# State-space stage: 32 narrow products in place of four products, a copy and eight transposes

## The chip, the cores and the metric

The kernel runs on one core of a Trainium2 chip. The time is that of the device for one execution, in microseconds (us); times inside an execution count from the start of its profiled span. Engines are TensorE (PE; its weight loads are listed apart as PEld), VectorE (DVE), ScalarE (ACT), GpSimd (POOL) and SyncE (SP), which issues most DMAs.

## The reference, cut to what matters

The program is one layer of a residual trunk on 2048 tokens of 1024 channels: a projection, three mixers (pooling, differential attention, a state-space mixer), gates, an output projection, then a mixture of experts. The change lies in the state-space mixer, which is, per group of 16 channels and 64 complex states:

```python
ar, ai = mag * jnp.cos(li * dt), mag * jnp.sin(li * dt)     # one complex number a per state
bur = jnp.einsum('bsgc,gpc->bsgp', ug, bbr)                  # inputs, 16 channels to 64 states
bui = jnp.einsum('bsgc,gpc->bsgp', ug, bbi)
_, _, xr, xi = lax.associative_scan(combine, (a_r, a_i, bur, bui), axis=1)   # x[t] = a x[t-1] + b u[t]
y = (jnp.einsum('bsgp,gcp->bsgc', xr, c_re) - jnp.einsum('bsgp,gcp->bsgc', xi, c_im))
```

The gates, whose matmuls are mixed into this stage, are `h @ gate_w + gate_b` with 3072 output columns.

## The kernel before, in words

Real and imaginary parts of 64 states stand on the 128 partitions. The 2048 tokens are cut into 256 pieces of SL = 8 tokens, so that 8 x 16 = 128 numbers per piece and group form a partition dimension. The 16 groups are worked through in four turns (TURNS) of GU = 4 groups. In a turn:

- VectorE makes E (`by_power`): for each of the four groups 8 x 16 columns, a power of a times B, with the power falling from 7 to 0 along the 8 (128 states by 128).
- TensorE transposes E into `bank[2]` (L1031), and VectorE copies that to M1 (L1299), which carries the inputs of a piece into its last state.
- The answer inside a piece is a triangular 128x128 matrix TT per group, made of C times a power of a times B. Before the change it is made in two steps. Four products (L1035) with a zero-padded c1 as weights add up K, 64 rows (4 groups x 16 outputs) by 128, in `bank[3]`; VectorE copies it to K (L1301), whose other 128 columns are zero; eight transposes (L1043) of windows of K that are shifted by 16 columns put the matrix in `bank[3]`; VectorE copies it, regrouped, to TT (L1303).
- Products with M1 (L1052) give the pieces' states; a scan of eight levels follows, in which VectorE makes R (L1313) from ScalarE's RJ (L1147), TensorE multiplies by it (L1064), and VectorE adds (L1320). Then L1073 and L1075 form the outputs with TT and M2.

The gate projection fills TensorE in between: `GateFill.group(pe, n)` is three 128x512 matmuls (L747 to L749) of unit n // 8; a unit has eight groups. Its result is taken from the bank by ScalarE (`out`, L733), and after odd units ScalarE also casts the next weights (`higher`, L719), from which GpSimd makes the low halves (`lower`, L726). All engines work their own instructions strictly in program order and meet at semaphores. The order is written out by hand: in a turn eight groups stand before the transposes of E, four between the products and the transposes of K, 32 in the scan and four behind it. Two semaphores matter: `u_copied` counts ScalarE's copies of u (to `ucp`, in the space of ycT) and of c1, two a turn; `k_made`, `k_copied` and `k_summed` link the two steps for TT.

Ahead of the turns TensorE does eight units of gates (units 0 to 7), and ScalarE puts the first copy of u (L1128) before it takes unit 7's result.

Of the kernel before, what the change touches and what calls it, by code (L numbers as in the profile page):

```python
# [22 lines left out]
P = 128  # L23
# [19 lines left out]
SL = 8  # L43
# [826 lines left out]
def stage_ssm(nc, g, uc, ycT, last, ahead, tiles, h_hi, h_lo):  # L870
# [4 lines left out]
    GU = 4  # L875
    LEVELS = (SC - 1).bit_length()
    with Stage(nc, "ssm") as s:
        UY = s.sb("UY", [P, 2, GROUPS, SL * 16])
        B1, B2 = s.sb("B1", [P, GROUPS, 16]), s.sb("B2", [P, GROUPS, 16])
        C1, C2 = s.sb("C1", [P, GROUPS, 16]), s.sb("C2", [P, GROUPS, 16])  # L880
# [7 lines left out]
        prev = s.sb("prev", [P, 2, GROUPS, SL])  # L888
# [1 line left out]
        ap = s.sb("ap", [P, 2, LEVELS, GROUPS])  # L890
        t = [s.sb(f"t{i}", [P, GROUPS]) for i in range(6)]
        dcol, glu, yc_hi, yc_lo = last["dcol"], last["glu"], last["yc_hi"], last["yc_lo"]
        E = s.sb("E", [P, GU, SL, 16])
        Et = s.sb("Et", [P, GU, SL, 16])
        M2 = s.sb("M2", [P, GU, SL, 16])
        c1 = s.sb("c1", [P, GU * 80])
        c1_own = c1[:].rearrange("p (g n) -> p g n", n=80)[:, :, 0:16]
        M1 = s.sb("M1", [P, GU, P])
        TT = s.sb("TT", [P, GU, P])
        X = s.sb("X", [P, GU, SC + 1])  # L900
# [5 lines left out]
        U = U.rearrange("p (b n) -> p b n", b=GU)  # L906
        apt = s.sb("apt", [P, 2, LEVELS, GU])
        ycp = s.sb("ycp", [P, 2, 4, P])
        K = s.sb("K", [GU * 16, 2 * P])
        bank = [s.ps(f"bank{i}", [P, 512]) for i in range(6)]  # L910
        names = ("small dve_done act_done exped exped2 wrapped sined turned placed c_turned ready "
                 "e_ready u_copied u_turned u_placed m_turned m_placed k_made k_copied k_summed k_placed v_summed v_placed "
                 "rj_ready r_ready stepped scanned y_summed y_placed m2_ready y_turned skipped squared "
                 "gated gelued glued opened y_high y_split set_up").split()
        q = {n: s.sem(n) for n in names}
# [6 lines left out]
        with nc.Block() as block:  # L922
# [68 lines left out]
            def _(pe):  # L991
# [25 lines left out]
                for tn in range(TURNS):  # L1017
                    ident = const(g, "ident")
                    base = (8 + 6 * tn) * KD
                    pe.wait_ge(q["u_copied"], 2 * tn + 1)  # L1020
                    for b in range(2):
                        for gi in (2 * b, 2 * b + 1):
                            for f in range(2):
                                at = (gi % 2) * SC + f * P
                                mm = pe.transpose(bank[b][:, at:at + P], ucp[:, f, gi, :], ident)
                        mm.then_inc(q["u_turned"], 1)
                    for done in range(8):
                        fill.group(pe, base + done)
                    pe.wait_ge(q["e_ready"], tn + 1)
                    for gi in range(GU):  # L1030
                        mm = pe.transpose(bank[2][:, gi * P:(gi + 1) * P], E[:, gi].rearrange("p s c -> p (s c)"), ident)  # L1031
                    mm.then_inc(q["m_turned"], 1)
                    pe.wait_ge(q["u_copied"], 2 * tn + 2)
                    for gi in range(GU):
                        mm = pe.matmul(bank[3][0:GU * 16, 0:P], c1[:, gi * 64:(gi + 1) * 64], E[:, gi].rearrange("p s c -> p (s c)"),  # L1035
                                       start=gi == 0, stop=gi == GU - 1)
                    mm.then_inc(q["k_made"], 1)
                    for done in range(8, 12):
                        fill.group(pe, base + done)

                    pe.wait_ge(q["k_copied"], tn + 1)
                    for i in range(SL):
                        mm = pe.transpose(bank[3][:, i * 64:(i + 1) * 64], K[:, (SL - 1 - i) * 16:(SL - 1 - i) * 16 + P],  # L1043
                                          ident[0:GU * 16, 0:GU * 16])
                    mm.then_inc(q["k_summed"], 1)
                    pe.wait_ge(q["m_placed"], tn + 1)
                    if tn:
                        pe.wait_ge(q["y_placed"], 2 * tn)
                    for b in range(2):
                        pe.wait_ge(q["u_placed"], 2 * tn + b + 1)  # L1050
                        for gi in (2 * b, 2 * b + 1):
                            mm = pe.matmul(bank[4 + b][:, (gi % 2) * SC:(gi % 2 + 1) * SC], M1[:, gi, :], U[:, gi, :], start=True, stop=True)  # L1052
                        mm.then_inc(q["v_summed"], 1)
                    pe.wait_ge(q["k_placed"], tn + 1)
                    for lv in range(LEVELS):
                        by = 1 << lv
                        for b in range(2):
                            for done in range(12 + 4 * lv + 2 * b, 14 + 4 * lv + 2 * b):
                                fill.group(pe, base + done)
                            pe.wait_ge(q["scanned"], (2 * LEVELS + 2) * tn + 2 * lv + b + 1)  # L1060
                            for gi in (2 * b, 2 * b + 1):
                                pe.wait_ge(q["r_ready"], GU * (LEVELS * tn + lv) + gi + 1)
                                at = (gi % 2) * SC
                                mm = pe.matmul(bank[(lv % 2) * 2 + b][:, at:at + SC - by], R[:, lv % 2, gi, :],  # L1064
                                               X[:, gi, 1:1 + SC - by], start=True, stop=True)
                            mm.then_inc(q["stepped"], 1)
                    for done in range(12 + 4 * LEVELS, 6 * KD):
                        fill.group(pe, base + done)
                    pe.wait_ge(q["scanned"], (2 * LEVELS + 2) * (tn + 1))
                    for f in range(2):  # L1070
                        for gi in range(GU):
                            to = bank[4 + f][:, gi * P:(gi + 1) * P]
                            pe.matmul(to, U[:, gi, f * P:(f + 1) * P], TT[:, gi, :], start=True, stop=False)  # L1073

                            mm = pe.matmul(to, X[:, gi, f * P:(f + 1) * P], M2[:, gi].rearrange("p i c -> p (i c)"),  # L1075
                                           start=False, stop=True)
                        mm.then_inc(q["y_summed"], 1)
# [26 lines left out]
            def _(act):  # L1104
# [18 lines left out]
                nc.scalar.activation(t[3][:], t[1][:], ACT.Sin).then_inc(q["sined"], 1)  # L1123
                nc.scalar.activation(t[5][:], t[4][:], ACT.Sin, scale=-1.0, bias=half_pi[:]).then_inc(q["sined"], 1)
                for u in range(1, 8):
                    if u == 7:
                        act.wait_ge(q["placed"], 8)
                        nc.scalar.copy(ucp[:], UY[:, :, 0:GU, :]).then_inc(q["u_copied"], 1)  # L1128
                    fill.out(act, u)

                for tn in range(TURNS):
                    mine = slice(tn * GU, (tn + 1) * GU)
                    if tn == 0:
                        act.wait_ge(q["set_up"], 1)
                        nc.scalar.copy(c1_own, C1[:, mine, :]).then_inc(q["u_copied"], 1)
                    for b in range(2):
                        act.wait_ge(q["u_turned"], 2 * tn + b + 1)
                        nc.scalar.copy(U[:, 2 * b:2 * b + 2, :].rearrange("p g n -> p (g n)"), bank[b][:]).then_inc(q["u_placed"], 1)
# [10 lines left out]
                    if tn + 1 < TURNS:  # L1149
                        after = slice((tn + 1) * GU, (tn + 2) * GU)  # L1150
                        act.wait_ge(q["u_turned"], 2 * tn + 2)
                        nc.scalar.copy(ucp[:], UY[:, :, after, :]).then_inc(q["u_copied"], 1)
                        act.wait_ge(q["k_made"], tn + 1)
                        nc.scalar.copy(c1_own, C1[:, after, :]).then_inc(q["u_copied"], 1)
                    fill.out(act, 12 + 6 * tn)
                    fill.out(act, 13 + 6 * tn)
                    for f in range(2):
# [45 lines left out]
            def _(dve):  # L1203
                link = Chain(dve, q["dve_done"])
                tt, ts = nc.vector.tensor_tensor, nc.vector.tensor_scalar
                link(nc.vector.memset(half_pi[:], math.pi / 2))
                link(nc.vector.memset(X[:], 0.0))
                link(nc.vector.memset(c1[:], 0.0))
                link(nc.vector.memset(K[:], 0.0))
                dve.wait_ge(q["c_turned"], 1)  # L1210
                link(nc.vector.tensor_copy(lrli[:].rearrange("p a b -> p (a b)"), bank[4][:, 0:32]))
                lr, li = lrli[:, 0, :], lrli[:, 1, :]
# [62 lines left out]
                for tn in range(TURNS):  # L1275
# [10 lines left out]
                        tt(out, out, tmp, ALU.add).then_inc(sem, 1)  # L1286
                    if tn:
                        dve.wait_ge(q["m2_ready"], tn)
                        dve.wait_ge(q["k_made"], tn)
                    by_power(E[:], Et[:], prev, B1, B2, q["e_ready"])  # L1290
                    if tn:
                        dve.wait_ge(q["rj_ready"], GU * LEVELS * tn)
                        dve.wait_ge(q["r_ready"], GU * LEVELS * tn)
# [3 lines left out]
                    by_power(M2[:], Et[:], pfwd, C1, C2, q["m2_ready"])  # L1297
                    dve.wait_ge(q["m_turned"], tn + 1)
                    nc.vector.tensor_copy(M1[:].rearrange("p g n -> p (g n)"), bank[2][:]).then_inc(q["m_placed"], 1)  # L1299
                    dve.wait_ge(q["k_made"], tn + 1)  # L1300
                    nc.vector.tensor_copy(K[:, 0:P], bank[3][0:GU * 16, 0:P]).then_inc(q["k_copied"], 1)  # L1301
                    dve.wait_ge(q["k_summed"], tn + 1)
                    nc.vector.tensor_copy(TT[:].rearrange("p g (i c) -> p g i c", c=16),  # L1303
                                          bank[3][:].rearrange("p (i g c) -> p g i c", i=SL, c=16)).then_inc(q["k_placed"], 1)
                    for b in range(2):
                        dve.wait_ge(q["v_summed"], 2 * tn + b + 1)
                        nc.vector.tensor_copy(X[:, 2 * b:2 * b + 2, 1:], bank[4 + b][:].rearrange("p (g n) -> p g n", g=2)).then_inc(q["scanned"], 1)
# [1801 lines left out]
```

## Time and profile before

| | us |
|---|---|
| median of three runs | 2866.51 (2866.28 to 2870.37) |
| profiled execution, its own time | 2870.37 |
| span of the profiled execution | 2868.5 |
| TensorE busy in the span | 2717.7 (95%) |
| VectorE busy | 1959.8 (68%) |
| ScalarE busy | 1511.4 (53%) |
| state-space stage, turns and what follows them | 1150 to 1480 of the span |

The mean granted TensorE clock of the execution is 0.977 of full speed, 2.4 GHz; the views give it per stretch, and its other level is 0.50 (1.2 GHz). "Busy" of a group counts overlapping instructions once. A matmul's own duration is longer than the distance to the next one, because matmuls overlap; the distance is what a stream of them costs. In a row, L is the line of the kernel file, xN the number of records, "idle" the time that the engine stood still just before, and after the arrow what ended it.

### The profile page before, as it was taken

How to read it: one execution, taken by the hardware profiler on the slowest of the kernel's cores; microseconds unless marked ns; L12 is line 12 of the kernel's file. 1: busy time of each engine (PE TensorE's matmuls, PEld its weight loads, DVE VectorE, ACT ScalarE, POOL GpSimd, SP SyncE). 2: the span in 40 equal slices, each digit the busy share in tenths (PEclk: the TensorE clock that was granted, in tenths of full speed). 3: DMA queues.
4: the chain of work that ended last, by engine and by line, in shares of the span. 5: the costliest groups of instructions: out<-in, count | busy, mean ns of one | idle time of the engine just before them, and what ended most of it. 6: DMA issues, size and time to landing. Idle time of an engine off the chain costs nothing. (4 is left out here: it accounts for less than half of the span.)

```text
span 2868.5 us, 41607 instructions
## 1 busy us (share of the span) xinstructions
PE 2717.7 (95%) x13546; PEld 2186.5 (76%) x13547; DVE 1959.8 (68%) x3202; ACT 1511.4 (53%) x2409; POOL 394.5 (14%) x287
## 2 busy tenths in 40 slices
PE   6999999999999997999989999978999999999996
PEld 5777887787778785888767878857777777777774
DVE  6754765646565565754557653458999999999984
ACT  4414664656566663333334431225777777777763
POOL 2101220000000001111100001111222232222211
PEclk8999999999999998999999999988999999999998
DMA  6475324141313227211268984438989989777884
GB/s 243 144 256 191 110 103 168 37 152 35 129 60 129 71 95 252 77 58 57 67 238 330 352 305 169 175 132 306 330 279 316 372 299 300 256 232 231 289 268 122
DMA packets 287583, 554.79 MB, mean 193 GB/s; under 512 B 28748, under 2 KB 95564, under 8 KB 285144
## 3 DMA queue, kind: packets, MB, share of 16 engines
q1 hardware_dynamic: 269048, 492.06, 48.0%
q0 software_dynamic: 14400, 52.44, 7.4%
q10 hardware_dynamic: 4000, 8.53, 0.9%
q8 instruction: 80, 1.31, 0.2%
q14 instruction: 55, 0.45, 0.1%
HBM read 418.21 MB, written 143.15 MB: 196 GB/s over the span
## 5 line engine op out<-in xcount | busy, mean ns | idle before, releaser
L2765 DVE TENSOR_TENSOR moe_w_lo<-moe_W,moe_w_hi 128x1024 fp32r<-128x1024 f32 x384 | 452.4, 1220 | 16.9 <-ACT moe_w_hi L2685 16.2
L2685 ACT CAST moe_w_hi<-moe_W 128x1024 fp32r (+1 forms) x384 | 398.8, 1053 | 98.8 <-PE moe_yb L2629 31.5
L1667 PE MATMUL project_bank<-h_lo,w_hi 128*128 128x512 f32 x512 | 200.8, 392 | 0.0
L355 PE MATMUL att_bank<-h_hi,w_hi 128*128 128x512 f32 x384 | 168.5, 439 | 7.5 <-PEq L141 4.2
L448 ACT ACTIVATE att_S<-att_S,att_nm,q_scale 128x128 f32<-128x128 f32 (+15 forms) x128 | 165.8, 1297 | 4.5 <-DVE att_nm L565 4.0
L2601 PE MATMUL moe_h1b<-moe_w_hi,moe_xT_hi 128*128 128x512 f32 x384 | 156.4, 407 | 4.8 <-DVE moe_xT_lo L2781 4.8
L556 DVE TENSOR_SCALAR_CACHE_REDUCE att_S<-att_bank 128x512 f32<-128x512 f32 x192 | 122.3, 687 | 54.4 <-PE att_bank L322 54.4
L726 POOL TENSOR_TENSOR w_lo<-w_raw,w_hi 128x1024 fp32r<-128x1024 f32 x15 | 38.5, 2564 | 830.4 <-ACT w_hi L719 830.4
L2603 PE MATMUL moe_h1b<-moe_w_hi,moe_xT_lo 128*128 128x512 f32 x384 | 151.6, 395 | 0.0
L357 PE MATMUL att_bank<-h_hi,w_lo 128*128 128x512 f32 x384 | 151.5, 394 | 0.0
L356 PE MATMUL att_bank<-h_lo,w_hi 128*128 128x512 f32 x384 | 151.1, 394 | 0.0
L2602 PE MATMUL moe_h1b<-moe_w_lo,moe_xT_hi 128*128 128x512 f32 x384 | 151.0, 393 | 0.0
L2601 PE MATMUL moe_h3b<-moe_w_hi,moe_xT_hi 128*128 128x512 f32 x384 | 149.6, 390 | 1.1 <-DVE moe_w_lo L2765 1.1
L343 PEld LDWEIGHTS att_bank<-att_val,att_aT 128*128 128x128 f32 x1088 | 136.6, 191 | 18.0 <-ACT att_aT L456 10.0
L2603 PE MATMUL moe_h3b<-moe_w_hi,moe_xT_lo 128*128 128x512 f32 x384 | 149.5, 389 | 0.0
L2602 PE MATMUL moe_h3b<-moe_w_lo,moe_xT_hi 128*128 128x512 f32 x384 | 149.4, 389 | 0.0
L343 PE MATMUL att_bank<-att_val,att_aT 128*128 128x128 f32 x1088 | 145.1, 278 | 3.3 <-ACT att_aT L456 3.3
L456 ACT COPY att_aT<-att_bank 128x512 f32<-128x512 f32 (+3 forms) x160 | 82.5, 518 | 92.8 <-PE att_bank L332 92.3
L2770 DVE TENSOR_TENSOR moe_w_lo<-moe_W,moe_w_hi 128x1024 fp32r<-128x1024 f32 x96 | 117.3, 1222 | 15.8 <-issue 8.2
L322 PE MATMUL att_bank<-shared 64*128 64x512 f32 (+2 forms) x960 | 121.2, 380 | 2.3 <-DVE att_S L556 2.3
L733 ACT ACTIVATE gate_out<-ssm_gate_bank,gate_bias 128x512 f32<-128x512 f32 x42 | 28.9, 688 | 171.3 <-PE ssm_gate_bank L749 169.1
L2959 POOL DMA_INDIRECT acc<-moe_y,moe_to_row x44 | 90.0, 2045 | 202.4 <-DVE moe_y L2816 200.7
(522 smaller groups left out, 7085.9 us busy)
## 6 DMA issues: line engine op xcount, KB each, us to landing
moe_W<-in_moe_w SPq DMA_DIRECT2D x96, 2048.0 KB
w_raw<-in_gate_w SPq DMA_DIRECT2D x48, 512.0 KB, 3.8
out_sg<-gateT SPq DMA_DIRECT2D x32, 768.0 KB, 6.6
gateT<-att_gates SPq DMA_DIRECT2D x48, 256.0 KB, 2.0
gateT<-gate_out SPq DMA_DIRECT2D x48, 256.0 KB, 2.1
early<-in_ada_w SPq DMA_DIRECT2D x8, 1024.0 KB, 12.8
project_spare<-in_x SPq DMA_DIRECT2D x16, 512.0 KB, 6.2
zT<-project_oz SPq DMA_DIRECT2D x32, 256.0 KB, 3.4
```

The lines of the kernel that those rows point to most:

```text
L343: mm = pe.matmul(bank[6][:, 0:P], aT[:, n % 2, j, :], val[:, 4 * c + j, :], start=4 * c + j == 0, stop=4 * c + j == i)
L355: pe.matmul(bank[7][:], w_hi[b][:, k, :], h_hi[:, k, at], start=k == 0, stop=False)
L356: pe.matmul(bank[7][:], w_hi[b][:, k, :], h_lo[:, k, at], start=False, stop=False)
L357: mm = pe.matmul(bank[7][:], w_lo[b][:, k, :], h_hi[:, k, at], start=False, stop=k == KD - 1)
L448: nc.scalar.activation(S[:, at, m, :n], S[:, at, m, :n], ACT.Exp, bias=nm[:, at, m:m + 1], scale=g["q_scale"][:, item // NT, item % NT, m: ...
L556: nc.vector.tensor_scalar(to, frm, 1.0, None, ALU.mult, ALU.max, accum_out=mx[:, at, m, c:c + 1]).then_inc(q["evacuated"], 1)
L1667: pe.matmul(bank[n % 4][:], w_hi[b][:, k, :], low[:, k, at512(tb)], start=False, stop=False)
L2601: pe.matmul(to[:], xT_hi[:, k, :], w_hi[:, at, part], start=k == 0, stop=False)
L2602: pe.matmul(to[:], xT_hi[:, k, :], w_lo[:, at, part], start=False, stop=False)
L2603: mm = pe.matmul(to[:], xT_lo[:, k, :], w_hi[:, at, part], start=False, stop=k == KD - 1)
L2685: nc.scalar.copy(w_hi[:, slot(p, first), :], raw(at, p)).then_inc(q["w13_high"], 1)
L2765: nc.vector.tensor_tensor(w_lo[:, own, :], raw(at, p), w_hi[:, own, :].bitcast(F32), ALU.subtract).then_inc(q["w1_low" if p < 4 else "w3_l ...
```

## The change

E gets room for 16 instead of 8 blocks of 16 columns per group, the second eight of them zero. A window of E that starts 0 to 7 blocks in, shifted into the zeros, is then itself the stationary operand of a product with the 16 columns of c1, and 32 such products (four groups by eight windows, 16 columns each) put TT's matrix straight into `bank[3]`. K, its copy, its transposes and the semaphores `k_made` and `k_copied` are gone; c1 is compact, and its next copy and the next E wait for `k_summed`. The four gate groups that stood behind the four products now stand ahead of the new ones. On ScalarE the first copy of u moves from before the result of unit 7 to behind it.

```diff
-        E = s.sb("E", [P, GU, SL, 16])
+        E = s.sb("E", [P, GU, 2 * SL, 16])
-        c1 = s.sb("c1", [P, GU * 80])
-        c1_own = c1[:].rearrange("p (g n) -> p g n", n=80)[:, :, 0:16]
+        c1 = s.sb("c1", [P, GU, 16])
-        K = s.sb("K", [GU * 16, 2 * P])
...
                     mm.then_inc(q["m_turned"], 1)
+                    for done in range(8, 12):
+                        fill.group(pe, base + done)
+
                     pe.wait_ge(q["u_copied"], 2 * tn + 2)
                     for gi in range(GU):
-                        mm = pe.matmul(bank[3][0:GU * 16, 0:P], c1[:, gi * 64:(gi + 1) * 64], E[:, gi].rearrange("p s c -> p (s c)"),
-                                       start=gi == 0, stop=gi == GU - 1)
-                    mm.then_inc(q["k_made"], 1)
-                    for done in range(8, 12):
-                        fill.group(pe, base + done)
-
-                    pe.wait_ge(q["k_copied"], tn + 1)
-                    for i in range(SL):
-                        mm = pe.transpose(bank[3][:, i * 64:(i + 1) * 64], K[:, (SL - 1 - i) * 16:(SL - 1 - i) * 16 + P],
-                                          ident[0:GU * 16, 0:GU * 16])
+                        for i in range(SL):
+                            at = gi * P + i * 16
+                            mm = pe.matmul(bank[3][:, at:at + 16], E[:, gi, SL - 1 - i:2 * SL - 1 - i, :].rearrange("p s c -> p (s c)"),
+                                           c1[:, gi, :], start=True, stop=True)
                     mm.then_inc(q["k_summed"], 1)
...
                 for u in range(1, 8):
-                    if u == 7:
-                        act.wait_ge(q["placed"], 8)
-                        nc.scalar.copy(ucp[:], UY[:, :, 0:GU, :]).then_inc(q["u_copied"], 1)
                     fill.out(act, u)
 
                 for tn in range(TURNS):
                     mine = slice(tn * GU, (tn + 1) * GU)
                     if tn == 0:
+                        act.wait_ge(q["placed"], 8)
+                        nc.scalar.copy(ucp[:], UY[:, :, mine, :]).then_inc(q["u_copied"], 1)
                         act.wait_ge(q["set_up"], 1)
-                        nc.scalar.copy(c1_own, C1[:, mine, :]).then_inc(q["u_copied"], 1)
+                        nc.scalar.copy(c1[:], C1[:, mine, :]).then_inc(q["u_copied"], 1)
...
-                        act.wait_ge(q["k_made"], tn + 1)
-                        nc.scalar.copy(c1_own, C1[:, after, :]).then_inc(q["u_copied"], 1)
+                        act.wait_ge(q["k_summed"], tn + 1)
+                        nc.scalar.copy(c1[:], C1[:, after, :]).then_inc(q["u_copied"], 1)
...
+                link(nc.vector.memset(E[:], 0.0))
                 link(nc.vector.memset(X[:], 0.0))
-                link(nc.vector.memset(c1[:], 0.0))
-                link(nc.vector.memset(K[:], 0.0))
...
-                        dve.wait_ge(q["k_made"], tn)
-                    by_power(E[:], Et[:], prev, B1, B2, q["e_ready"])
+                        dve.wait_ge(q["k_summed"], tn)
+                    by_power(E[:, :, 0:SL, :], Et[:], prev, B1, B2, q["e_ready"])
...
-                    dve.wait_ge(q["k_made"], tn + 1)
-                    nc.vector.tensor_copy(K[:, 0:P], bank[3][0:GU * 16, 0:P]).then_inc(q["k_copied"], 1)
                     dve.wait_ge(q["k_summed"], tn + 1)
-                    nc.vector.tensor_copy(TT[:].rearrange("p g (i c) -> p g i c", c=16),
-                                          bank[3][:].rearrange("p (i g c) -> p g i c", i=SL, c=16)).then_inc(q["k_placed"], 1)
+                    nc.vector.tensor_copy(TT[:].rearrange("p g n -> p (g n)"), bank[3][:]).then_inc(q["k_placed"], 1)
```

TensorE's program in the first turn, from the last gate matmul ahead of the transposes of E to the products with M1, before the change (in a row: line, operation, output and inputs, shape of the output, how many):

```order
L749 MATMUL ssm_gate_bank<-shared,w_lo 128x512
L1031 MATMUL ssm_bank<-consts,ssm_E 128x128 x4
L1035 MATMUL ssm_bank<-ssm_E,ssm_c 64x128 x4
L747 MATMUL ssm_gate_bank<-late_hi,w_hi 128x512
...
L749 MATMUL ssm_gate_bank<-late_hi,w_lo 128x512
L1043 MATMUL ssm_bank<-consts,ssm_K 128x64 x8
L1052 MATMUL ssm_bank<-ycT,ssm_M 128x256 x4
```

The same place in the changed kernel, whose line numbers are a few lower:

```order
L749 MATMUL ssm_gate_bank<-shared,w_lo 128x512
L1029 MATMUL ssm_bank<-consts,ssm_E 128x128 x4
L747 MATMUL ssm_gate_bank<-late_hi,w_hi 128x512
...
L749 MATMUL ssm_gate_bank<-late_hi,w_lo 128x512
L1038 MATMUL ssm_bank<-ssm_c,ssm_E 128x16 x32
L1047 MATMUL ssm_bank<-ycT,ssm_M 128x256 x4
```

Twelve gate matmuls (four groups) stand at the dots and around them in both; the two sorts of K work around them have become one block of 32 behind them.

ScalarE's program at the end of the first eight gate units and the start of turn 0, before the change (ycT<-ssm_UY is the copy of u, gate_out the result of a gate unit, gw_hi the cast of the next weights):

```order
L733 ACTIVATE gate_out<-ssm_gate_bank,gate_bias 128x512
L1128 COPY ycT<-ssm_UY 128x1024
L733 ACTIVATE gate_out<-ssm_gate_bank,gate_bias 128x512
L719 CAST gw_hi<-w_raw 128x1024
L1135 COPY ssm_c<-ssm_C 128x4x16
L1138 COPY ycT<-ssm_bank 128x512 x2
```

And in the changed kernel:

```order
L733 ACTIVATE gate_out<-ssm_gate_bank,gate_bias 128x512 x2
L719 CAST gw_hi<-w_raw 128x1024
L1127 COPY ycT<-ssm_UY 128x1024
L1129 COPY ssm_c<-ssm_C 128x64
L1132 COPY ycT<-ssm_bank 128x512 x2
```

The copy of u has moved behind the result of unit 7 and the cast that belongs to it.

## Rows read from the trace of the kernel before

**Rows 1.** Busy time of each engine (records) in one stretch.

```profile
core 0: us, PE busy (x) PEld busy (x) DVE busy (x) ACT busy (x) POOL busy (x), PEclk, DMA share, GB/s
1150.00:1480.00 330.00, 321.01 (x1547) 262.20 (x1546) 194.15 (x418) 116.63 (x264) 46.65 (x19) 1.00 0.26 88
```

**Rows 2.** Waits, 1150 to 1480: total us, times, longest.

```profile
DVE ssm_M L1299 <- PE ssm_bank L1031: 13.6, 4, 4.1
DVE ssm_TT L1303 <- PE ssm_bank L1043: 13.3, 4, 3.3
...
PE ssm_bank L1064 <- DVE ycT L1313: 7.4, 8, 1.6
```

**Rows 3.** Timeline of TensorE, first turn: start, length, what.

```profile
1193.05 0.60 PE L1031 MATMUL ssm_bank<-consts,ssm_E 128*128 128x128 f32 x4
1193.58 1.09 PE L1035 MATMUL ssm_bank<-ssm_E,ssm_c 128*64 128x128 f32 x8
1194.60 0.50 PE L747 MATMUL ssm_gate_bank<-late_hi,w_hi 128*128 128x512 f32 x1
...
1197.55 0.71 PE L1043 MATMUL ssm_bank<-consts,ssm_K 64*128 64x64 f32 x8
1198.19 1.99 PE L1052 MATMUL ssm_bank<-ycT,ssm_M 128*128 128x256 f32 x8
```

**Rows 4.** Timeline of VectorE, same place.

```profile
1193.69 0.69 DVE L1299 COPY ssm_M<-ssm_bank 128x512 f32<-128x512 f32 x1 [1.39 <-PE ssm_bank L1031]
...
1198.30 0.69 DVE L1303 COPY ssm_TT<-ssm_bank 128x512 f32<-128x512 f32 x1 [3.30 <-PE ssm_bank L1043]
```

**Rows 5.** Groups of matmuls, whole span: count, busy us, mean ns.

```profile
L343 PE MATMUL att_bank<-att_val,att_aT 128*128 128x128 f32 x1088 | 145.1, 278 | 3.3 <-ACT att_aT L456 3.3
L1636 PE MATMUL project_bank<-consts,project_spare 128*128 128x2 f32 x128 | 15.1, 240 | 0.0
```

**Rows 6.** Busy times as in rows 1, around the end of L1692.

```profile
37.31:40.72 3.41, 3.41 (x31) 3.32 (x30) 0.00 (x0) 0.00 (x0) 0.00 (x0) 1.00 0.69 228
40.72:43.36 2.64, 0.00 (x1) 0.03 (x1) 2.29 (x4) 2.06 (x5) 0.00 (x0) 0.50 0.52 137
```

**Rows 7.** Timeline of TensorE, start of the program.

```profile
6.95 3.57 PE L1682 MATMUL project_bank<-project_one,project_o_hi 1*128 1x1 f32 x16 [6.95 <-DMA project_oz<-in_norm_g]
...
13.79 3.55 PE L1682 MATMUL project_bank<-project_one,project_oz 1*128 1x1 f32 x16
...
33.42 3.67 PE L1653 MATMUL project_bank<-consts,project_spare 128*128 128x128 f32 x16 [4.99 <-DVE project_spare L1848]
36.89 3.83 PE L1692 MATMUL project_bank<-consts,early 128*128 128x1 f32 x32
```

**Rows 8.** Busy times as in rows 1, of rests and what follows.

```profile
28.43:30.48 2.05, 0.00 (x0) 0.00 (x0) 1.19 (x1) 1.43 (x4) 0.00 (x0) 1.00 0.95 385
...
1076.70:1081.80 5.10, 0.01 (x1) 0.00 (x0) 0.00 (x0) 0.69 (x1) 0.00 (x0) 1.00 0.81 301
...
1146.60:1150.00 3.40, 3.40 (x11) 2.81 (x12) 2.35 (x15) 1.91 (x4) 0.00 (x0) 0.51 0.43 134
...
1208.10:1211.50 3.40, 3.38 (x15) 2.89 (x16) 1.58 (x4) 0.99 (x3) 0.00 (x0) 1.00 0.56 157
```

**Rows 9.** Timelines of TensorE and ScalarE ahead of the first turn.

```profile
1186.70 1.03 PE L1025 MATMUL ssm_bank<-consts,ycT 128*128 128x128 f32 x8
...
1182.05 1.04 ACT L1128 COPY ycT<-ssm_UY 128x1024 f32<-128x1024 f32 x1
1186.90 0.69 ACT L733 ACTIVATE gate_out<-ssm_gate_bank,gate_bias 128x512 f32<-128x512 f32 x1 [3.81 <-PE ssm_gate_bank L749]
1187.49 1.04 ACT L719 CAST gw_hi<-w_raw 128x1024 fp32r<-128x1024 f32 x1
1188.43 0.24 ACT L1135 COPY ssm_c<-ssm_C 128x64 f32<-128x64 f32 x1
```

**Rows 10.** Timeline of VectorE, start of the stage.

```profile
1146.67 0.19 DVE L1211 COPY ssm_lrli<-ssm_bank 128x32 f32<-128x32 f32 x1 [10.97 <-PE ssm_bank L1007]
```

More of the change, by code:

```diff
@@ L908, in stage_ssm @@
         ycp = s.sb("ycp", [P, 2, 4, P])
-        K = s.sb("K", [GU * 16, 2 * P])
         bank = [s.ps(f"bank{i}", [P, 512]) for i in range(6)]
         names = ("small dve_done act_done exped exped2 wrapped sined turned placed c_turned ready "
-                 "e_ready u_copied u_turned u_placed m_turned m_placed k_made k_copied k_summed k_placed v_summed v_placed "
+                 "e_ready u_copied u_turned u_placed m_turned m_placed k_summed k_placed v_summed v_placed "
                  "rj_ready r_ready stepped scanned y_summed y_placed m2_ready y_turned skipped squared "
@@ L1030, in _ @@
                     for gi in range(GU):
-                        mm = pe.transpose(bank[2][:, gi * P:(gi + 1) * P], E[:, gi].rearrange("p s c -> p (s c)"), ident)
+                        mm = pe.transpose(bank[2][:, gi * P:(gi + 1) * P], E[:, gi, 0:SL, :].rearrange("p s c -> p (s c)"), ident)
                     mm.then_inc(q["m_turned"], 1)
+                    for done in range(8, 12):
+                        fill.group(pe, base + done)
                     pe.wait_ge(q["u_copied"], 2 * tn + 2)
                     for gi in range(GU):
-                        mm = pe.matmul(bank[3][0:GU * 16, 0:P], c1[:, gi * 64:(gi + 1) * 64], E[:, gi].rearrange("p s c -> p (s c)"),
-                                       start=gi == 0, stop=gi == GU - 1)
-                    mm.then_inc(q["k_made"], 1)
-                    for done in range(8, 12):
-                        fill.group(pe, base + done)
-                    pe.wait_ge(q["k_copied"], tn + 1)
-                    for i in range(SL):
-                        mm = pe.transpose(bank[3][:, i * 64:(i + 1) * 64], K[:, (SL - 1 - i) * 16:(SL - 1 - i) * 16 + P],
-                                          ident[0:GU * 16, 0:GU * 16])
+                        for i in range(SL):
+                            at = gi * P + i * 16
+                            mm = pe.matmul(bank[3][:, at:at + 16], E[:, gi, SL - 1 - i:2 * SL - 1 - i, :].rearrange("p s c -> p (s c)"),
+                                           c1[:, gi, :], start=True, stop=True)
                     mm.then_inc(q["k_summed"], 1)
```

## Prediction

> **What bounds the kernel now.** I read the busy times of the state-space stage first, then the waits in it, then the timeline of its first turn. From 1150 to 1480 us, where all four turns lie, TensorE is busy 321.0 of 330 us at a granted clock of 1.00 [rows 1]; of the 9 us that are left, 7.4 are waits for VectorE inside the scan [rows 2]. The gate matmuls fill every other hole. VectorE is busy 194 us there and waits for TensorE at every place the change touches: 13.6 us before the copy of M1 and 13.3 us before the copy of TT, both over four turns [rows 2]. So a microsecond more or less in TensorE's row moves the end of the stage by a microsecond, and a wait of TensorE that is new costs its full length. What is taken off VectorE here gives nothing. The stages behind it start after a barrier of all engines, so they move with it.
>
> **What goes, per turn.** In a turn TensorE issues the four products for K at 1193.58 and is at the next gate matmul at 1194.60, and it issues the eight small transposes at 1197.55 and is at the next matmul at 1198.19 [rows 3]. That is 1.02 + 0.64 = 1.66 us of TensorE's row. The copy of K leaves VectorE, which then waits 3.30 us for the transposes anyway [rows 4]: worth nothing. The copy of TT now reads its bank straight through; the copy of M1, which does so already, takes the same 0.69 us as TT's strided one [rows 4], so that is worth nothing either.
>
> **What comes, per turn.** 32 matmuls in fp32, each with its own 128x128 window of E to load and 16 columns to stream. An fp32 product has two records in this trace: the four written for L1035 in a turn show as x8 [rows 3]. (The eight transposes of L1043 show as x8 as well, one each.) So each turn gets 64 records, and the question is their spacing. No row has 16 columns, so I bound it. From below: one column. In the full-clock part of the L1692 block 31 matmul records and 30 loads fill 3.41 us, 0.112 us each [rows 6]; as a group, with its tails, the two-column kind takes 15.1/128 = 0.118 us [rows 5]. From above: 128 columns, 145.1/1088 = 0.133 us [rows 5]. Going from one column to 128 adds a fifth, so it is the load that is paid, and 16 columns lie by the lower end: I take 0.112, and 64 x 0.112 = 7.2 us at full clock; 0.133 would be 8.5.
>
> **The clock in that block.** This is the step that decides the size. Two stretches show what TensorE's clock does when the engine is never idle but streams next to nothing. First, 48 records of one column on one row run from 6.95 to 17.3 us without a hole and keep a spacing of (13.79 - 6.95)/32 = 0.214 us to the end [rows 7]; one-column loads and matmuls at full clock take 0.112, so this is the half-speed spacing, and 10.4 us of such work did not bring the clock up. Transposes of 128 columns, which start at half speed at 33.42 with 3.67/16 = 0.23 us each [rows 7], do bring it up: it is 1.00 from 37.31 [rows 6]. Second, L1692 itself: from 37.31 to 40.72 TensorE is busy 3.41 of 3.41 us with one-column matmuls, and in the stretch that begins at 40.72 the clock is 0.50, although the engine has only just stopped [rows 6]. In both, small matmuls behave like rest. The new block is longer than this one and has no larger matmul in it, so I expect the clock to fall inside it in each of the four turns.
>
> When it falls, from rows on rest: after 28.43 the clock stays 1.00 for 2.05 us of rest and then falls, so that the transposes at 33.42 start slow (two more stretches, from 52.27 and 212.7 us, are alike), and after 1076.7 it stays 1.00 for 5.1 us [rows 8]. I take 3.5 us, between the ends 2.05 and 5.1. By then 3.5/0.112 = 31 records are done, and 33 follow at 0.214, 7.1 us: the block lasts 10.6 us. With a fall after 2.05 us: 18 records, then 46 x 0.214, in all 11.9 us. With 5.1 us: 45, then 19, in all 9.2 us. Behind the block the low clock goes on into the matmuls of L1052 and the gates. A low stretch with TensorE at work holds 3.40 us of busy time [rows 8] (one more, from 112.4 us, is alike), and half of it is lost, 1.7 us; part of such a stretch lies already in the block's own sum, so I take 1.1, between 0.7 and 1.7. Per turn 10.6 + 1.1 - 1.66 = 10.0 us, and 40.2 us for four turns. Ends: 9.2 + 0.7 - 1.66 = 8.2 (33 us) and 11.9 + 1.7 - 1.66 = 11.9 (48 us).
>
> The Trainium skill (TensorE: Matmul & The Clock Gate, "HAM oscillation — how this bites in real kernels") puts the risk in gaps between bursts of matmuls, in which TensorE waits. By that rule a block without a gap would keep its full clock: 7.2 - 1.66 = 5.5 us per turn, the rival B below. The 3.41 us of L1692, busy throughout, speak against it.
>
> **The move on ScalarE.** The first copy of u stood before the seventh gate result; it now stands behind it and behind the cast of the next weights. Before, it ran at 1182.05, under gate matmuls, and TensorE could start the transposes of u at 1186.70, right after its last gate matmul. Now ScalarE first waits for that last gate matmul, as it does at 1186.90, then does L733 and L719, free at 1188.43, and only then the copy, 1.04 us [rows 9]. TensorE waits in order for it, with all its gate work queued behind: it starts at about 1189.5 instead of 1186.70, 2.8 us late, once. Nothing covers that. A rest of 2.05 us was followed by half clock; the rests of 1.6 us in the scan [rows 2] were not, the clock is 1.00 behind the first of them, from 1208.1 [rows 8]; so this one most likely brings a low stretch of its own, at most 1.7 us and with its chance 1.4 us more. Sum of the move: 4.2 us, between 2.8 and 4.5. For the copy of c1, now behind the products, ScalarE is late in the turn at both places and waits for neither.
>
> **The rest.** The zeroing of E replaces that of c1 and K, ahead of a wait of 10.97 us [rows 10]: nothing. E is written with a stride in fp32; should its three operations be slower, VectorE has 13.6/4 = 3.4 us a turn before M1 [rows 2]. The four gate groups now stand before the wait instead of behind the products; they are the same matmuls.
>
> **Sum.** 40.2 + 4.2 = 44.4 us. The profiled execution took 2870.4 us (span 2868.5), so it becomes 2914.8. The median of the three runs is 2866.5, 3.9 below the profiled one, which gives 2911. The forecast's own range is 2866.5 + 33 + 2.8 = 2902 to 2866.5 + 48 + 4.5 = 2919.
>
> **Rivals.** B: the clock stays up in the block, because loads count as work. For it: loads are busy 3.32 of 3.41 us in the one-column block, and the clock did last through it [rows 6]. Against it: it was low right behind, and in the stretch of 10.4 us it never rose. Then 4 x 5.5 = 22 us, + 4.2: 2893; with 0.133 spacing 2898.
> C, the other side: the 32 products cost only the columns they stream, since consecutive windows of E are nearly the same weights and their loads would go under other matmuls. 0.133 x 16/128 = 0.017 us, 64 of them 1.1 us, a turn 0.6 us shorter; with 2.8 us for the wait of the first turn 2866.5 - 2.4 + 2.8 = 2867, no change. It becomes a gain once the spacing is below (1.66 - 2.8/4)/64 = 0.015 us. The one-column row at 0.112 us speaks against it [rows 6]. The Trainium skill (TensorE: Matmul & The Clock Gate, "Back-to-back issue gap") lists matmuls of 1 to 64 columns at about 60 cycles, some 25 ns: by that figure the block would be about an estimated 1.6 us, and the change free but for the wait.
> D: only the K block as forecast, but the wait on ScalarE hidden: 2866.5 + 40.2 = 2907, inside the forecast's range. I see no cover for it and count it there.
>
> **Chances.** Forecast with D 0.80, B 0.15, C 0.05. To leave no more than 2 in 10 out, the range goes to B's middle and to the forecast's upper end: 2890 to 2919. A measurement of this kernel tells about 0.2% (6 us) from no change: slower by more than that 0.95, within it 0.03, faster 0.02.
>
> **What would show it.** In the changed profile the 32 products should be 128 x 2 = 256 records over the four turns, with a busy sum near 42 us; near 29 says B, near 5 says C. Inside each block the mean duration should rise and the granted clock of the stretch should be 0.5 for its last part and for one to three us behind it; B shows 1.00 throughout. TensorE should have one new wait of about 2.7 us on ScalarE's copy before the first turn's transposes. The waits of VectorE before TT should grow by the block's length and those inside the scan stay near 55 us. The forecast is wrong if the way from the transposes of E to the products with M1, 5.1 us in the first turn before (1193.05 to 1198.19), grows by under 5 us a turn, or if the stages after this one change by more than 3 us.

## The result, and the profile after

| | us |
|---|---|
| changed kernel, median of three runs | 2915.5 (2912.84 to 2918.68) |
| kernel before, median of three runs | 2866.51 (2866.28 to 2870.37) |
| ratio | 1.0161, 95% interval 1.0137 to 1.0183 |
| profiled execution: its own time, span | 2914.86, 2913.0 |

The change makes the kernel 49 us slower by the medians; the two profiled spans differ by 44.5 us, and these are what the working below is held against. All of it lies in the state-space stage: from its first transpose to the first matmul of the next stage there are 362.3 us before (1133.57 to 1495.9) and 407.8 us after (1133.69 to 1541.5), 45.5 more, and what follows takes 1372.6 and 1371.5 us. Executions of the changed kernel differ by more than those of the kernel before: sixteen are on record, from 2900.7 to 2920.2 us with a median of 2913, while thirteen of the kernel before, run beside f1 to f3, lie from 2862.8 to 2874.0.

Busy time of each engine (records in brackets), granted clock of TensorE, in stretches of the changed kernel's execution; the first row answers to [rows 1]:

```profile
core 0: us, PE busy (x) PEld busy (x) DVE busy (x) ACT busy (x) POOL busy (x), PEclk, DMA share, GB/s
1150.00:1526.00 376.00, 364.34 (x1732) 305.55 (x1731) 192.63 (x418) 117.69 (x266) 46.65 (x19) 0.93 0.23 77
1187.30:1190.60 3.30, 3.24 (x12) 2.95 (x13) 3.23 (x3) 1.32 (x4) 1.49 (x1) 0.50 0.13 36
1198.50:1204.20 5.70, 5.70 (x53) 5.69 (x51) 0.00 (x0) 0.04 (x1) 0.00 (x0) 1.00 0.00 0
1204.30:1206.80 2.50, 2.50 (x14) 2.50 (x13) 0.00 (x0) 0.00 (x0) 0.00 (x0) 0.50 0.00 0
1206.80:1211.10 4.30, 4.30 (x11) 3.47 (x12) 1.91 (x3) 0.00 (x0) 0.00 (x0) 0.50 0.00 0
1263.30:1265.70 2.40, 2.40 (x24) 2.40 (x22) 0.00 (x0) 0.00 (x0) 0.00 (x0) 1.00 0.03 7
1265.70:1274.50 8.80, 8.80 (x43) 8.80 (x43) 0.00 (x0) 0.00 (x0) 0.00 (x0) 0.50 0.00 0
1274.50:1279.30 4.80, 4.80 (x13) 3.89 (x13) 2.32 (x5) 0.00 (x0) 0.00 (x0) 0.50 0.00 0
...
1331.20:1333.90 2.70, 2.70 (x26) 2.66 (x25) 0.00 (x0) 0.06 (x1) 0.00 (x0) 1.00 0.00 0
```

TensorE is as busy as ever (364.3 of 376 us), but its clock is lower: 0.93 on average, where it was 1.00. Below, "the block" is the 32 products of a turn, which are 64 records. It is best read in three pieces. In the second turn (1263.3 on) some 24 records pass in 2.40 us at full clock; then about 41 need 8.80 us at 0.50, some 0.21 us each (the 43 of the row take in records that lie across its edges); and the low clock goes on for 4.80 us into work that has nothing to do with the block. At no time in the block does TensorE stand still. The first turn's block is the mild one: 5.70 us at full clock, 2.50 at half.

The group of the 32 products over four turns, in the list of groups (busy us, mean ns of one):

```profile
L1038 PE MATMUL ssm_bank<-ssm_c,ssm_E 128*128 128x16 f32 x256 | 41.9, 317 | 0.0
```

Its 41.9 us are the largest new item of the stage. Waits of the stage, cut to those that matter here of the stage (total us, times, longest):

```profile
DVE ssm_X L1310 <- PE ssm_bank L1059: 58.3, 60, 1.6
DVE ssm_TT L1294 <- PE ssm_bank L1038: 49.6, 4, 13.4
DVE ssm_M L1292 <- PE ssm_bank L1029: 15.1, 4, 4.1
...
PE ssm_bank L1059 <- DVE ycT L1303: 7.4, 8, 1.6
PE ssm_bank L1023 <- ACT ycT L1127: 2.7, 1, 2.7
```

VectorE's wait before TT went from 13.3 to 49.6 us [rows 2] and cost nothing; its waits inside the scan (L1310) are 58.3 us; TensorE's for VectorE in the scan stayed at 7.4 us [rows 2]. One wait of TensorE is new, 2.7 us. It is here, in the timelines of TensorE and ScalarE, to be held against [rows 9]:

```profile
1184.31 0.39 PE L749 MATMUL ssm_gate_bank<-late_hi,w_lo 128*128 128x512 f32 x1
1187.36 1.97 PE L1023 MATMUL ssm_bank<-consts,ycT 128*128 128x128 f32 x8 [2.66 <-ACT ycT L1127]
...
1184.74 0.69 ACT L733 ACTIVATE gate_out<-ssm_gate_bank,gate_bias 128x512 f32<-128x512 f32 x1 [4.75 <-PE ssm_gate_bank L749]
1185.33 1.03 ACT L719 CAST gw_hi<-w_raw 128x1024 fp32r<-128x1024 f32 x1
1186.26 1.05 ACT L1127 COPY ycT<-ssm_UY 128x1024 f32<-128x1024 f32 x1
```

Gate result, cast and copy stand in a row after TensorE's last gate matmul, and the eight transposes of u take 1.97 us where they took 1.03: the clock is at 0.50 from 1187.3 to 1190.6, right behind the wait.

### The profile page after: what moved, and what is told of

Its sections match the earlier page's. It is cut to its first block and busy times, and to the rows that moved or that the text cites. A ratio compares the mean times of both kernels' runs of the same rounds, so it can differ in the third digit from the quotient of the medians.

```text
span 2913.0 us, 41986 instructions
## 1 busy us (share of the span) xinstructions
PE 2761.6 (95%) x13738; PEld 2230.1 (77%) x13739; DVE 1957.6 (67%) x3197; ACT 1510.4 (52%) x2409; POOL 390.6 (13%) x287
## 5 line engine op out<-in xcount | busy, mean ns | idle before, releaser
L2755 DVE TENSOR_TENSOR moe_w_lo<-moe_W,moe_w_hi 128x1024 fp32r<-128x1024 f32 x384 | 451.8, 1216 | 17.9 <-ACT moe_w_hi L2675 16.6
L343 PEld LDWEIGHTS att_bank<-att_val,att_aT 128*128 128x128 f32 x1088 | 136.6, 191 | 18.0 <-ACT att_aT L456 10.0
L343 PE MATMUL att_bank<-att_val,att_aT 128*128 128x128 f32 x1088 | 145.1, 278 | 3.3 <-ACT att_aT L456 3.3
```

The source lines that it names most:

```text
L343: mm = pe.matmul(bank[6][:, 0:P], aT[:, n % 2, j, :], val[:, 4 * c + j, :], start=4 * c + j == 0, stop=4 * c + j == i)
L2755: nc.vector.tensor_tensor(w_lo[:, own, :], raw(at, p), w_hi[:, own, :].bitcast(F32), ALU.subtract).then_inc(q["w1_low" if p < 4 else "w3_l ...
```

## The experiments

Theory T was that the block is slow because matmuls of few columns let TensorE's clock fall as if the engine rested, and that the low clock outlasts the block. Rival R took the 64 loads of 128x128 themselves for the cost, rival C the streamed columns. Each kernel ran beside the kernel before, on the same chip.

**e1_wide_128.** Eight times the columns in every product:

```diff
-  mm = pe.matmul(bank[3][:, at:at + 16], E[:, gi, SL - 1 - i:2 * SL - 1 - i, :]..., c1[:, gi, :], ...)
+  mm = pe.matmul(bank[3][:, i % 4 * P:(i % 4 + 1) * P], E[:, gi, SL - 1 - i:2 * SL - 1 - i, :]..., E[:, gi, 0:SL, :]..., ...)
```

> The changed kernel, but each of the 32 products per turn streams the 128 columns of E in place of the 16 of c1 (so TT, and with it the mixer's output, is not computed). Theory T (the block is slow because matmuls of few columns let TensorE's clock fall): eight times the columns, and the clock stays 1.00; the records are 0.133 us apart, the block 8.5 us in place of 8.3 to 11.3, and nothing is slow behind it. Turns of 56.3 + 8.5 - 1.7 = 63.2 us in place of 67.97, some 4 x 4.3 = 17 us less than the changed kernel: about 2899. Rival R (the block is slow because 64 loads of 128x128 follow one another, whatever streams behind them): the clock falls as before, the block is as long or longer: 2915 to 2925.

Measured: 2892.4 us, ratio 1.0088 (1.0071 to 1.0105); the changed kernel has 1.0161. From its list of groups:

```profile
L1038 PE MATMUL ssm_bank<-ssm_E 128*128 128x128 f32 x256 | 29.2, 275 | 0.0
```

The block of the second turn and what follows it, as stretches (columns as above):

```profile
1266.46:1273.60 7.14, 7.14 (x66) 7.14 (x64) 0.00 (x0) 0.02 (x1) 0.00 (x0) 1.00 0.01 2
1273.60:1278.00 4.40, 4.40 (x22) 3.72 (x21) 3.34 (x8) 0.00 (x0) 0.00 (x0) 1.00 0.00 0
```

The 64 loads are the same and the columns eight times as many, yet the block falls from an average 10.3 us to 7.14 at a clock of 1.00, and nothing behind it is slow. R is out: it is not the loads that lower the clock. The expected spacing was too dear: 128 columns come at 7.14/64 = 0.112 us, as one column does, not at the 0.133 of L343. The turns take 61.4 us instead of 68.0. Widths between 16 and 128 columns were run only in the last seven products of g1 below, so from which width on the clock holds stays open.

**e2_one_col.** `at:at + 16` and `c1[:, gi, :]` become `at:at + 1` and `c1[:, gi, 0:1]`.

> The changed kernel, but each product streams 1 column of c1 in place of 16 (TT is not computed). Theory T and rival R both say: the time goes by the loads and the clock falls, so nothing changes: 2915, block of 10 to 12 us. Rival C (narrow matmuls cost what they stream): 15/16 of the block goes, 4 x 10 us less: 2875.

Measured: 2917.2 us, ratio 1.0174 (1.0157 to 1.0191), where the changed kernel has 1.0161. From its list of groups:

```profile
L1038 PE MATMUL ssm_bank<-ssm_c,ssm_E 128*128 128x1 f32 x256 | 44.0, 308 | 0.0
```

The block of the second turn in its two clocks, and what follows:

```profile
1270.40:1273.10 2.70, 2.70 (x26) 2.68 (x25) 0.00 (x0) 0.04 (x1) 0.00 (x0) 1.00 0.02 6
1273.20:1281.40 8.20, 8.20 (x40) 8.20 (x40) 0.00 (x0) 0.00 (x0) 0.00 (x0) 0.50 0.00 0
1281.40:1286.80 5.40, 5.40 (x14) 4.30 (x15) 2.96 (x7) 0.00 (x0) 0.00 (x0) 0.50 0.00 0
```

A sixteenth of the columns, the same block and the same fall: 44.0 us busy against 41.9. C is out. (The result feeds the router of the experts, and with other values there the last stage did one block of experts fewer, 376 instead of 384 matmuls in a group of that stage. In the profiled execution this gained nothing: from the first matmul behind the state-space stage to the end there are 1370.9 us, against 1371.5 in the changed kernel, as two waits of TensorE in the experts grew from 1.1 to 12.7 us and from 7.9 to 11.4. The turns do not hang on it: 68.0 and 67.9 us for the second and third, as in the changed kernel.)

**e3_mixed.** The twelve gate groups ahead of the block go into it:

```diff
-  for done in range(8):
-      fill.group(pe, base + done)
   pe.wait_ge(q["e_ready"], tn + 1)
...
-  for done in range(8, 12):
-      fill.group(pe, base + done)
...
       mm = pe.matmul(bank[3][:, at:at + 16], ...)
+      p = gi * SL + i
+      if (p + 1) * 12 // 32 > p * 12 // 32 and p < 31:
+          fill.group(pe, base + p * 12 // 32)
   mm.then_inc(q["k_summed"], 1)
+  fill.group(pe, base + 11)
```

> The changed kernel, but the twelve gate groups that stand ahead of the block (8 before the transposes of E, 4 behind them) are spread evenly between its 32 products; same work, other order. Theory T: wide matmuls fill more than half of the stretch, the clock stays 1.00, the 64 narrow records cost 0.112 us each, 7.2 us a turn; 12 changes between the two kinds cost perhaps 0.1 us each. A turn is 56.3 + 7.2 - 1.7 + 1.2 = 63.0 us in place of 67.97: 4 x 4.6 = 18 us less than the changed kernel, about 2897. Rival R (the loads themselves are slow, or slow down the clock): at most the low stretch behind the block goes, 4 x 2: 2907 or more.

Measured: 2908.0 us, ratio 1.0144 (1.0127 to 1.0161). By its total the experiment missed, and the total is the one that R had named. By its turns it did not miss: the transposes of u of the four turns start at 1193.31, 1271.48, 1332.97 and 1394.45, so the second and third turn take 61.5 us, 6.5 less than in the changed kernel, and the first takes 78.2. The stretch ahead of the first turn's mixture, one inside it, and one inside the second turn's:

```profile
1193.30:1196.80 3.50, 1.97 (x9) 1.57 (x9) 3.43 (x4) 1.27 (x3) 1.45 (x1) 0.50 0.19 57
1200.00:1224.00 24.00, 24.00 (x85) 21.20 (x84) 0.00 (x0) 3.02 (x9) 0.00 (x0) 0.50 0.03 11
1275.00:1285.00 10.00, 10.00 (x67) 9.00 (x66) 0.00 (x0) 1.56 (x5) 0.00 (x0) 1.00 0.04 12
```

The same mixture holds the clock at 1.00 where it begins at 1.00, and does not bring it up in 24 us where it begins at 0.50. In the first turn the clock is at 0.50 from 1193.3 on, right behind the wait of 2.66 us for the copy of u, and a wait of 1.52 us for E follows before the mixture begins.

**e4_copy_back.** The copy of u stands before unit 7's result again; the rest of the change stays.

> The changed kernel, but ScalarE's first copy of u stands before the result of unit 7 again, as in the kernel before. My reading: the 2.66 us wait of TensorE ahead of the first turn goes, and the low stretch of the clock behind it (1.6 us lost between the transposes of u and those of E): 4.3 us less, 2911. Rival: the wait only moves to the next thing that TensorE needs from ScalarE or VectorE (c1, E), and under 1 us is gained: 2915.

Measured: 2910.0 us (2903.7 to 2915.6), ratio 1.0159 (1.0142 to 1.0177), where 2911 was expected and 2915 by the rival. The interval overlaps that of the changed kernel, whose ratio is 1.0161, so the totals alone settle nothing. In the trace the wait is gone; the waits of TensorE in the stage are

```profile
PE ssm_bank L1059 <- DVE ycT L1304: 7.4, 8, 1.6
PE ssm_bank L1079 <- ACT ssm_ycp L1161: 1.6, 1, 1.6
```

and the stretch up to the first block's fall shows the full clock:

```profile
1180.00:1200.40 20.40, 20.40 (x120) 17.78 (x119) 13.49 (x32) 7.51 (x16) 2.39 (x1) 1.00 0.28 91
```

From the transposes of u to those of E there are 6.33 us (1186.03 to 1192.36), against 7.96 in the changed kernel: 1.6 us, the low stretch behind the wait. The four blocks of this run lasted 9.2, 10.5, 8.7 and 8.7 us, 9.3 on average against 10.3: the clock fell later in three of them, after about 4.9, 5.3 and 5.3 us.

**f2_before_moved.** The move of the copy alone, in the kernel before, as the diff of the change shows it.

> The kernel before with one edit of the change alone: ScalarE's first copy of u stands behind unit 7's result. Theory: one wait of TensorE of 2.66 us and about 1.6 us of low clock behind it: 2867 + 4.3 = 2871. Rival: the wait is given back later in the stage (the waits of VectorE in the scan): 2867 to 2868.

Measured: 2872.3 us, ten runs, against 2869.0: ratio 1.0016 (1.0005 to 1.0027), that is 1.4 to 7.7 us slower. The expected 4.3 us lie in the middle. The wait is among those of TensorE in its trace:

```profile
PE ssm_bank L1064 <- DVE ycT L1312: 7.4, 8, 1.6
PE ssm_bank L1025 <- ACT ycT L1132: 2.7, 1, 2.7
```

and the low stretch lies right behind it:

```profile
1195.40:1198.80 3.40, 3.40 (x13) 2.92 (x12) 3.33 (x4) 1.17 (x2) 1.33 (x1) 0.50 0.21 51
```

**f1_mixed_back.** e3 and e4 together.

> e3_mixed with ScalarE's first copy of u back before unit 7's result (e4_copy_back), so that TensorE reaches the first turn at full clock. Theory T, as sharpened by e3 (a mixture of narrow and wide matmuls keeps the level at which it begins; only turn 0 of e3 was slow, because the wait ahead of it had lowered the clock): all four turns at full clock, 61.5 us each, as turns 1 to 3 of e3: the kernel before + 4 x 5.15 = 2888. Rival: turn 0 is slow for its own sake (the wait for E at 1196.8 comes first): e3 less 4.3 us: 2904.

Measured: 2902.0 us (2895.2 to 2916.3), ratio 1.0128 (1.0089 to 1.0168). The rival, 2904, had it. The wait for u is gone, but in the first turn E is not ready: the eight gate groups that had stood ahead of its transposes had also covered its making. From the timeline of TensorE:

```profile
1185.42 1.03 PE L1023 MATMUL ssm_bank<-consts,ycT 128*128 128x128 f32 x8
1191.31 1.11 PE L1027 MATMUL ssm_bank<-consts,ssm_E 128*128 128x128 f32 x4 [4.85 <-DVE ssm_E L1279]
```

And the stretch that begins there:

```profile
1191.30:1221.20 29.90, 29.89 (x104) 26.45 (x105) 3.42 (x6) 3.02 (x9) 0.00 (x0) 0.50 0.08 25
```

The mixture again starts low and stays low, 29.9 us. In the second turn, where it starts at full clock, it stays there (1266.9 to 1282.8, clock 1.00).

**g2_mixed_from_1.** The same as f1, but with the first turn in the order of the changed kernel; only the second to fourth turns mix.

> f1_mixed_back with turn 0 in the order of the changed kernel (eight gate groups ahead of the transposes of E, so that the making of E is covered), and the mixture in turns 1 to 3 alone. Theory: turn 0 as in e4_copy_back, 64.7 to 66.4 us; turns 1 to 3 begin at full clock and take 61.5 us each: 2867 + 9.2 + 3 x 5.15 = 2892. Rival: the mixture does not hold the clock on every execution: about 2900.

Measured: 2895.0 us, ratio 1.0088 (1.0066 to 1.0111), expected 2892. The turns take 66.35, 61.5 and 61.5 us, and the mixture of the second runs at full clock:

```profile
1249.90:1266.50 16.60, 16.60 (x113) 15.12 (x112) 3.62 (x6) 4.59 (x12) 0.62 (x1) 1.00 0.15 48
```

**f3_few_products.** `for i in range(SL)` becomes `for i in range(1)`: 4 of the 32 products.

> The changed kernel with 4 of its 32 products a turn (one window per group; TT is otherwise left from what the bank held). All else of the change stays. Theory: all that the change costs in a turn is the block; a turn is 56.33 - 1.66 + 8 x 0.112 = 55.6 us, the clock stays 1.00, and the kernel is 2867 - 4 x 0.8 + 4.3 = 2868. Rival: something else of the change costs (E written with a stride, the gate groups ahead of the wait, c1's later copy): 2872 or more.

Measured: 2846.8 us, ratio 0.9934 (0.9918 to 0.9951). The expected total, 2868, is missed by 21 us, for a reason that lies outside the stage: with other values for the router the last stage did two blocks of experts fewer. A group that every such block runs eight times, in this kernel and in the changed one:

```profile
L2579 PE MATMUL moe_xb<-consts,moe_x 128*128 128x128 f32 x368 | 48.6, 276 | 9.4 <-DMA moe_x<-h,moe_idx 9.4
```

```profile
L2579 PE MATMUL moe_xb<-consts,moe_x 128*128 128x128 f32 x384 | 51.4, 278 | 7.9 <-DMA moe_x<-h,moe_idx 7.9
```

That is 46 blocks against 48; from the first matmul behind the state-space stage to the end it takes 1343.5 us against 1371.5. The total therefore says nothing of the change. The turns do: the transposes of u of the second to fourth start at 1243.22, 1298.38 and 1353.57, so a turn takes 55.2 us, expected 55.6, before the change 56.3. So the block is all that the change costs in a turn; the strided E, the order of the gate groups and the later copy of c1 together cost nothing.

It is even 0.4 us less than expected. TensorE in the first turn, to be held against [rows 3]:

```profile
1194.41 0.60 PE L1029 MATMUL ssm_bank<-consts,ssm_E 128*128 128x128 f32 x4
1194.77 0.48 PE L747 MATMUL ssm_gate_bank<-late_hi,w_hi 128*128 128x512 f32 x1
...
1197.61 0.96 PE L1038 MATMUL ssm_bank<-ssm_c,ssm_E 128*128 128x16 f32 x8
1198.41 1.76 PE L1047 MATMUL ssm_bank<-ycT,ssm_M 128*128 128x256 f32 x7
```

From the transposes of E to the products with M1 there are 4.00 us, 0.80 of them the eight records that are left; before there were 5.14. So 1.94 us of K work were removed, not 1.66. The rest lies in the neighbours: the transposes of E hold TensorE for 0.36 us where they took 0.53, and the four gate groups for 2.84 where they took 2.95.

**g1_wide_c1.** The whole result kept, the columns of c1 streamed eight times over, the copy of u back:

```diff
+  width = min(P, 512 - at)
-  mm = pe.matmul(bank[3][:, at:at + 16], E[...], c1[:, gi, :], start=True, stop=True)
+  mm = pe.matmul(bank[3][:, at:at + width], E[...],
+                 c1[:, gi, :].unsqueeze(1).broadcast_to([P, width // 16, 16]), start=True, stop=True)
```

> The changed kernel, whole result kept, with two edits: each product streams its 16 columns of c1 eight times over (128 columns, 7 of the 32 products fewer, down to 16, where the bank ends; what lies beyond a window's own 16 columns is written over by the next product), and ScalarE's first copy of u is back before unit 7's result. Theory T: the clock stays 1.00 in and ahead of the turns, the block is 7.15 us as in e1, a turn 61.4 us: the kernel before + 4 x 5.1 = 2888, 27 us less than the changed kernel for eight times the columns. Rival: only e1's operands held the clock up, or the last seven narrower products let it fall: 2895 or more.

Measured: 2891.4 us, ratio 1.0069 (1.0051 to 1.0086), expected 2888. The whole stage runs at full clock again:

```profile
1150.00:1500.00 350.00, 340.94 (x1735) 285.46 (x1734) 193.88 (x425) 117.68 (x265) 46.64 (x19) 1.00 0.23 80
```

The block takes 7.06 us in each turn, and a turn 61.47. 24 us of the changed kernel's time are won back; some 4.6 of them belong to the copy of u (f2), the rest to columns that TensorE streams and nobody needs, up to eight times as many as before. It is the fastest form of the change that was run, and still 20 us slower than the kernel before: 64 loads take 7.1 us where four products and eight transposes took 1.7 to 2. No version that computes the whole result beats the kernel before.

## Why the prediction held, and where its terms were off

The median, 2915.5, lies in the range 2890 to 2919, 4.5 us above the 2911 forecast; from the profiled execution 2914.8 was forecast and 2914.9 came. That close a hit is luck in part: single executions lie up to 20 us apart, and one term that was off by 5 us and more in one direction met several small ones in the other, as the last item adds up.

- **What bounds the stage: shown.** What was added to TensorE's row came out at the end of the stage (+45.5 us there, +44.5 in the span), and VectorE's wait before TT grew by 36 us without moving it. The way from the transposes of E to the products with M1, 5.14 us before, is 11.45 in the first turn and 14.49 in the second, so it grew by more than the 5 us that had been named as the least.
- **The removed work: shown, and undersized.** 1.66 us a turn had been read off the two places of the K work. A turn less its block is 61.42 - 7.14 = 54.28 us in e1 and 61.47 - 7.06 = 54.41 in g1, against 56.33 before: 1.9 to 2.05 us were removed, as f3 says too, 1.0 to 1.6 us more over four turns than was taken.
- **The records and their spacing: shown, at full clock.** 256 records, as forecast; 51 loads pass in 5.70 us at full clock, 0.112 us each. The upper bound of 0.133 us was not needed: e1 has 0.112 with 128 columns.
- **The clock falls inside the block in all four turns: shown,** by the stretches above, and by e1 and e3 against the two other readings. B, the rival at 0.15, would have had 29 us busy in the group; 42 had been named for the forecast, 41.9 came. The fall was put at 3.5 us into the block; it came after 5.7, 2.5, 2.7 and 3.0 us, 3.5 on average, and the blocks lasted 8.3, 11.3, 11.0 and 10.7 us, on average 10.3 against 10.6 forecast. The rule on gaps of the Trainium skill (TensorE: Matmul & The Clock Gate, "HAM oscillation — how this bites in real kernels") would have left the clock alone; the stretch from 1265.7 to 1274.5, busy 8.80 of 8.80 us and at 0.50, decides against reading it as the only way down.
- **One of the two stretches that it was read from: weaker than told.** For the 48 one-column records at the start of the program the prediction says half speed. The view of that stretch, which it does not show, has the granted clock at 1.00:

```profile
6.90:17.30 10.40, 10.35 (x48) 10.31 (x48) 7.95 (x4) 0.00 (x0) 0.00 (x0) 1.00 1.00 413
```

  Half speed was taken from the spacing of 0.214 us alone. The clock column may be the one that is wrong there: the 128x512 fp32 records that follow in the kernel before (L1687) take up to 1193 ns, where those of L1640 take 590 on average, and the column still says 1.00. But then this stretch shows a spacing and no clock. What carries the step is L1692 before the result, and the blocks themselves since.
- **The low clock behind the block: mis-sized.** The step "part of such a stretch lies already in the block's own sum, so I take 1.1" is the one that was off. The clock stayed low for 4.3, 4.8, 5.3 and 6.0 us behind the blocks, 20.4 in all, and the turns show the price: from the first transposes of u to the first transposes behind the last turn there are 227.1 us before and 272.0 after. Of the 44.9 us more, 1.6 lie ahead of the first block and 41.3 are blocks, while 7.7 to 8.2 were saved by the removed work; so 9.7 to 10.2 us, about 2.5 a turn, lie behind the blocks, where 4.4 in all were forecast. That is half of the 20.4. The upper end, 1.7, was taken from low stretches with 3.40 us of work; the trace of the kernel before also had one with 6.01 us, which the prediction passed over:

```profile
1081.80:1088.60 6.80, 6.01 (x14) 4.78 (x15) 5.90 (x4) 1.04 (x1) 3.62 (x1) 0.50 0.70 217
```

  A low stretch is not over with the work that caused it; half of its full length should have stood there.
- **The move on ScalarE: the mechanism and its size shown.** 2.66 us of wait for 2.8 forecast, and 1.6 us behind it for 1.4 (f2: 4.6 us in all, interval 1.4 to 7.7). Yet in the profiled execution only 0.5 us more passed from the stage's start to the first transposes of u, where a wait of 2.66 lies. The execution before had lost some 1.7 us there to a low stretch of its own (1146.60 to 1150.00 at 0.51 [rows 8]); this one had none:

```profile
1146.60:1150.00 3.40, 3.40 (x17) 2.80 (x16) 1.66 (x10) 2.84 (x4) 0.00 (x0) 1.00 0.23 86
```

- **The bounds of the block.** 9.2 to 11.9 us had been given. The eight blocks of the changed kernel and of e4 lasted 8.3 to 11.3 us; two of e4's and one of the changed kernel's are shorter than the lower bound, because the clock fell later than 5.1 us into them (5.7 us in the first turn above). The place of the fall varies from turn to turn and from run to run, and with it the total by some us; what sets it was not looked into.
- **How the terms add up.** Against the forecast, 5.3 to 5.8 us more lay behind the blocks. Against that stand 1.0 to 1.6 us of removed work, 1.1 us in the blocks (41.3 for 42.4), 2.1 us of luck ahead of the first turn, and 1.1 us in the stages behind. The move added 0.1 more than forecast. The sum is the forecast again, by cancelling.

Two of the later expectations failed by their mechanism, and f3's by its total. e3 was summed as if a mixture had one speed; at what clock it begins had not been asked. f1 took away the gate groups that covered the making of E in the first turn, which only its rival had counted.

## What to carry to other kernels

Count a narrow matmul by its load, and a long run of narrow matmuls as rest: they cost the load's time, 0.112 us a record here, and if nothing wide stands between them the clock halves and stays low for the work behind them, 4.3 to 6.0 us of it here. Before fewer steps and fewer waits are bought with more matmuls, ask what the engine that is the bound pays: here a copy and a wait of VectorE, which were hidden, went for 5.1 us of TensorE a turn at full clock (g1), and 10.8 at the clock that the block itself brings about. And work that stands behind the last matmul of a phase on an in-order engine (here one copy on ScalarE moved by one result and one cast) is a stall of its full length, with a slow start behind it.

## What the runs showed of the hardware beyond that

- An fp32 matmul with a 128x128 load of its own costs no more with 128 columns than with one: 7.14 us for 64 records with 128 columns, 0.112 us each, as in the one-column block [rows 6]. With 128 columns the clock stays up, so that the kernel with eight times the columns is the faster one, 2892 (e1) against 2915 us.
- The same mixture of narrow and wide matmuls held either clock: 24.0 and 29.9 us at 0.50 without a change, 16.6 us at 1.00 (e3, f1, g2). Where it was low, the clock was already at 0.50 when it began, behind a wait of 2.66 or 4.85 us. A mixture in the first turn that begins at full clock was not run.
